# The gate matmuls' input of the RG-LRU branch, split by ScalarE and VectorE instead of GpSimd

**Trace summary.** How to read it: one execution, slowest core, us unless ns; L and a number is a source line. 1 busy time by engine, 2 the same in 40 slices (tenths; PEclk the granted TensorE clock), 3 DMA queues, 4 the chain that set the end, 5 groups by cost and what they waited for, 6 DMA issues and landing times.

```text
span 428.7 us, 6314 instructions; the slowest of 8 cores (422.2 to 428.7 us)
## 1 busy us (share of the span) xinstructions
PE 383.9 (90%) x2424; PEld 333.7 (78%) x2424; DVE 281.6 (66%) x470; ACT 180.9 (42%) x301; POOL 195.3 (46%) x135
## 2 busy tenths in 40 slices
PE   5799999629997996199999999999999999999993
PEld 4578888514873896199998998978998998899981
DVE  2792799499998989991131531144447988887674
ACT  3782102573537900242220132032345866666554
POOL 3899099955379579038700084949524000000000
PEclk9979999957998799589999999999999999999999
DMA  7982613200423364201007999992489999999501
GB/s 165 334 270 99 200 52 143 89 10 0 143 103 98 98 235 155 103 0 50 2 2 244 274 316 339 343 346 103 151 276 307 323 306 328 326 341 335 205 0 49
DMA packets 23068, 77.86 MB, mean 182 GB/s; under 512 B 3680, under 2 KB 4096, under 8 KB 22912
## 3 DMA queue, kind: packets, MB, share of 16 engines
q1 hardware_dynamic: 22176, 74.59, 53.4%
q10 hardware_dynamic: 864, 2.88, 2.0%
HBM read 76.94 MB, written 0.52 MB: 181 GB/s over the span
## 4 chain that ended last, share of the span: by engine, by line
PE 56%; DVE 26%; POOL 5%; DMA 5%; ACT 4%; issue 2%; SPq 1%; DVEq 0%; POOLq 0%; ACTq 0%
PE ps L620 17%; PE ps L1057 7%; PE ps L1085 5%; PE ps L818 5%; PE ps L684 4%; DVE lru_xc L1385 4%; DVE bsum L1490 3%; PE ps L963 3%; PE ps L628 3%; DMA raw_gla<-wstream 3%; POOL w_lo L493 2%; DVE lru_ix L1407 2%; DMA raw_own<-wstream 2%; PE ps L610 2%; PE ps L992 2%
## 5 line engine op out<-in xcount | busy, mean ns | idle before, releaser
L493 POOL TENSOR_TENSOR w_lo<-raw_own,w_hi 128x1024 fp32r<-128x1024 f32 x22 | 58.6, 2662 | 1.8
L488 POOL TENSOR_SCALAR w_hi<-raw_own 128x1024 fp32r<-128x1024 f32 x23 | 32.7, 1421 | 27.1 <-PE ps L610 17.7
L488 POOL TENSOR_SCALAR w_hi<-raw_gla 128x1024 fp32r<-128x1024 f32 x11 | 11.5, 1046 | 52.8 <-DMA raw_gla<-wstream 39.5
L493 POOL TENSOR_TENSOR w_lo<-raw_gla,w_hi 128x1024 fp32r<-128x1024 f32 x11 | 26.0, 2366 | 0.9
L620 PEld LDWEIGHTS ps<-ht,raw_h 128*128 128x128 f32 x208 | 24.6, 190 | 0.6
L620 PE MATMUL ps<-ht,raw_h 128*128 128x130 f32 x208 | 24.9, 274 | 0.0
L1164 ACT ACTIVATE lru_ra<-ps,par 128x512 f32<-128x512 f32 x8 | 5.5, 688 | 45.7 <-PE ps L658 45.7
L628 PE MATMUL ps<-a_hi,w_hi 128*128 128x512 f32 x64 | 20.9, 409 | 0.8 <-DVE lru_xr L1367 0.8
L620 PE MATMUL ps<-h_own,raw_h 128*128 128x130 f32 x64 | 9.4, 316 | 13.4 <-ACT vT L1200 13.4
L628 PE MATMUL ps<-a_lo,w_hi 128*128 128x512 f32 x64 | 20.6, 404 | 0.0
L628 PE MATMUL ps<-a_hi,w_lo 128*128 128x512 f32 x64 | 20.3, 399 | 0.0
(11 more groups left out here) (291 smaller groups left out, 1176.0 us busy)
## 6 DMA issues: line engine op xcount, KB each, us to landing
raw_own<-wstream SPq DMA_DIRECT2D x54, 512.0 KB, 7.4
raw_gla<-wstream SPq DMA_DIRECT2D x39, 512.0 KB, 9.5
raw_h<-wstream SPq DMA_DIRECT2D x28, 512.0 KB, 7.4
x<-xT SPq DMA_DIRECT2D x7, 512.0 KB, 11.2
raw_own<-xtok SPq DMA_DIRECT2D x7, 512.0 KB, 3.3
raw_h<-wstream ACTq DMA_DIRECT2D x4, 512.0 KB, 5.4
mem_raw<-memT SPq DMA_DIRECT2D x1, 1024.0 KB, 6.2
raw_own<-wstream SPq DMA_DIRECT2D x2, 384.0 KB, 9.3
```

The lines of the kernel that those rows point to most:

```text
L488: pool.tensor_scalar(w_hi[:, i % SPLIT, :], raw(n)[:, :], 1.0, 1.0, ALU.mult, ALU.mult).then_inc(s_hi["pool"], 1)
L493: pool.tensor_tensor(w_lo[:, SPLIT_AT[n] % SPLIT, :], raw(n)[:, :], w_hi[:, SPLIT_AT[n] % SPLIT, :].bitcast(F32), ALU.subtract).then_inc(s ...
```

**Timings so far.**

| | before |
|---|---|
| median of 2 runs | 430.01 us (429.26 to 430.75) |
| profiled execution, its own time | 430.59 us |
| its span, slowest core (all cores) | 428.7 us (422.2 to 428.7) |
| busy: PE, PEld | 383.9 us (90%), 333.7 us (78%) |
| busy: DVE, ACT, POOL | 281.6 us (66%), 180.9 us (42%), 195.3 us (46%) |
| mean granted TensorE clock, by core | 0.944 to 0.957 of full speed |
| chain that ended last | PE 56%, DVE 26%, POOL 5%, DMA 5%, ACT 4% |

**Reference program.**

```python
xc = _causal_dwconv(xr, conv_lru_w[l], conv_lru_b[l])          # width 4

def _rglru(xc, w_a, b_a, w_x, b_x, lam):
    xb = xf.reshape(bsz, s, LRU_HEADS, LRU_BLOCK)              # 8 blocks of 64
    r = sigmoid(einsum('bshi,hij->bshj', xb, w_a) + b_a)
    i = sigmoid(einsum('bshi,hij->bshj', xb, w_x) + b_x)
    log_a = -LRU_C * r * softplus(-lam)
    a = exp(log_a)
    mult = sqrt(-expm1(2.0 * log_a))                           # 1 at the first token
    bterm = mult * (i * xf)
    h[t] = a[t] * h[t-1] + bterm[t]                            # associative scan over the sequence
```

**Patch.** The high part of a tile is now one whole-tile pass of ScalarE (`Identity` with an fp32r output), the low part one whole-tile subtraction on VectorE. GpSimd has no part in it, so its list keeps only the weights and the memory. The gate matmuls of both halves wait for the whole tile. On ScalarE the pass for tile 0 stands ahead of all sigmoids, the one for tile 1 behind tile 0's sigmoids and ahead of its tanh, those for tiles 2 and 3 behind the square root of tiles 1 and 2. On VectorE the subtractions stand behind the evacuations named in the diff.

```diff
-            def gate_input(t):
-
-                b = lru[t % 2]
-                pool.wait_ge(s_xc, t + 1)
-                if t >= 2:
-
-                    pool.wait_ge(s_y, t - 1)
-                for half in range(2):
-                    hs = slice(half * HALF, (half + 1) * HALF)
-                    pool.tensor_scalar(b["xc_hi"][:, hs], b["xc"][:, hs], 1.0, 1.0, ALU.mult, ALU.mult).then_inc(s_xch, 1)
-                    pool.wait_ge(s_xch, 2 * t + half + 1)
-                    pool.tensor_tensor(b["xc_lo"][:, hs], b["xc"][:, hs], b["xc_hi"][:, hs].bitcast(F32),
-                                       ALU.subtract).then_inc(s_xcs, 1)
-
-
-            after = {("xr", 2): (gate_weights, lambda: gate_input(0)), ("gk", 0): (lambda: gate_input(1), memory),
-                     ("k", 0): (lambda: gate_input(2),), ("k", 1): (lambda: gate_input(3),)}
+            after = {("xr", 2): (gate_weights,), ("gk", 0): (memory,)}
@@ gates(t, half) @@
-                pe.wait_ge(s_xcs, u + 1)
+                pe.wait_ge(s_xcs, t + 1)
@@ scalar @@
             load_table(ACT.Sigmoid)
+            def round_gate_input(t):
+                act.wait_ge(s_xc, t + 1)
+                if t >= 2:
+
+                    act.wait_ge(s_y, t - 1)
+                b = lru[t % 2]
+                act.activation(b["xc_hi"][:, :], b["xc"][:, :], ACT.Identity).then_inc(s_xch, 1)
+
+            round_gate_input(0)
             for t in range(LRU_TILES):
@@
+                if t == 0:
+                    round_gate_input(1)
                 act.wait_ge(s_sig, 4 * t + 4)
                 act.wait_ge(s_spd, 1)
@@
                 act.activation(b["ts"][:, :], b["ts"][:, :], ACT.Sqrt).then_inc(s_rec, 1)
+                if t in (1, 2):
+                    round_gate_input(t + 1)
@@ vector @@
+            def gate_input_rest(t):
+                b = lru[t % 2]
+                dve.wait_ge(s_xch, t + 1)
+                dve.tensor_tensor(b["xc_lo"][:, :], b["xc"][:, :], b["xc_hi"][:, :].bitcast(F32),
+                                  ALU.subtract).then_inc(s_xcs, 1)
+
@@
                 evacuate_own(("xg", i), xg[:, i, :])
+            gate_input_rest(0)
             branch(1)
@@
                 evacuate_own(("og", i), og[:, i, :])
+            gate_input_rest(1)
             dve.wait_ge(s_marks, 16)
             recurrence(0)
             branch(2)
             evacuate_own(("og", 2), og[:, 2, :])
+            gate_input_rest(2)
@@
                 evacuate_own(("q", j), qq[:, j, :], DK ** -0.5)
+            gate_input_rest(3)
             recurrence(2)
             evacuate(kk[:, 0, :], ("k", 0))
```

**Predicted.** VectorE was taken to set the pace from 47 to 135 us. Direct cost +5.1 us, less 6 us of stretching by GpSimd, plus 2 us given back, made +1 us: 431 us, range 424.5 to 437.

**Effect.** The kernel now needs 1.3% more time.

| | before | changed |
|---|---|---|
| median, in the comparison | 430.91 us (10 runs) | 435.7 us (11 runs) |
| ratio to before, 95% interval | | 1.013 (1.0101 to 1.0159) |
| profiled execution, its time; its span | 430.59; 428.7 us | 436.15; 434.4 us |
| span of all cores | 422.2 to 428.7 us | 427.1 to 434.4 us |
| busy: DVE, ACT, POOL | 281.6, 180.9, 195.3 us | 285.6, 185.1, 177.9 us |

A forecast was written before the change was run, and what follows sets the result against it.

The forecast's parts named there:

- the forecast of a small change: Whole kernel: within 2% of the time before, chance 0.88; faster by over 2% 0.06, slower by over 2% 0.06.
- the 1 us that the sum gave: Whole kernel: +5.1 us direct cost, -6 us stretching removed, +2 us given back, so +1 us, 431 us.
- the slower case that the prediction had named: Whole memory subtraction (4.5 us) and one more weight split (2.4 us) block VectorE's chain, giving about 437 us.
- VectorE sets the pace from 47 to 135 us: Convolutions, tiny operations and recurrences: the chain of waits runs through VectorE almost without a break.
- What VectorE loses by then shifts the rest rigidly: After 135 us: whatever VectorE gains or loses by then moves everything behind it by the same amount.
- The direct price is 5.1 us: VectorE's path: three subtractions 3.7 us, plus about 0.3 and 1.1 us waiting for rounding; tile 1's subtraction is hidden.
- GpSimd's gate work stretches VectorE by about 6 us: Near the four splits: about 1.3, 2.3, 0.5 and 2 us of VectorE stretching go; about 2 us are given back.
- the term of -4 us: VectorE's chain: 6 us of stretching removed, less 2 us given back as GpSimd's other work moves forward.
- The memory's subtraction may slide into the chain of tiny operations: GpSimd's 4.51 us subtraction, before hidden in VectorE's wait, may move beside the tiny operations; part of the 2 us given back.

**Why the prediction was right on the side and the range, and where its sum missed.**

In what follows the "first key tile" is the moment when VectorE begins to evacuate the first tile of k, counted from its first evacuation of the RG-LRU branch. "Stretch" is what VectorE's instructions up to there took beyond the shortest time of the same form.

The prediction was 431 us, about no change, within 424.5 to 437; the changed kernel took 435.7 us against 430.91, ratio 1.013 (1.0101 to 1.0159). The range held it, the forecast of a small change held, and the loss, 5.6 us by the ratio, was bigger than the 1 us that the sum gave. It came close to the slower case that the prediction had named, 437 us, in which more of GpSimd's work slides onto VectorE's chain. Step by step:

- *VectorE sets the pace from 47 to 135 us.* Right. With each of VectorE's four new subtractions done twice, the kernel took 1.0221 times the time before, against 1.013 with them once. That is 3.9 us (give or take 1.8) for three passes of 1.22 us on the path, and the first key tile came 3.8 us later.
- *What VectorE loses by then shifts the rest rigidly.* Only in part. The median core lost 5.9 us up to the first key tile and 3.3 us up to the end, the slowest 8.3 us and 8.3 us.
- *The direct price is 5.1 us, with the subtraction of tile 1 hidden in VectorE's wait for ScalarE.* Right as the bare price. A pass took 1.22 us and a rounding 1.06 us; VectorE waited 0.3 and 0.9 us for the roundings of tiles 0 and 2, and its wait for ScalarE's factors shrank from 5.8 to 4.65 us. That makes four passes, 4.9 us, and 0.1 us of waiting. But the pass for tile 0 was itself stretched, to 3.34 us on the slowest core, which the prediction had not allowed for and which the stretch below holds.
- *GpSimd's gate work stretches VectorE by about 6 us, and taking it away gives these back, less 2 us for what moves forward.* This is the step that failed: the term of -4 us measured +1 us. The stretch of VectorE's instructions up to its evacuation of the first key tile was 26.5 us before and 27.6 us in the median core after, though GpSimd had 17.4 us less to do. The terms by themselves can be read where GpSimd waited at its old places and did nothing there: on five of eight cores the stretch was then 20.9 to 22.3 us. So on such cores the gate work had been worth about 4 us of stretch and not 6, and what moves forward cost some 5 us and not 2 (27.6 against 22.3).
- *The memory's subtraction may slide into the chain of tiny operations.* It did: a tiny operation lasted 4.45 us beside its 4.60 us. But other work had left that part, and on core 4 the stretch between the second evacuation of the branch and the first recurrence even fell, from 15.0 to 12.8 us. What wasn't priced high enough was the other move. The gate inputs in GpSimd's list had worked as a brake: GpSimd stood still until VectorE had convolved a tile, and the splits of the streamed key weights came behind that. Without them these splits start when their DMA lands. The first memory-key split moved from 79.0 to 63.6 us after the first evacuation, and between VectorE's third and fourth evacuation of the branch the stretch went from 3.1 to 9.2 us (both on core 4).

The main cause of the loss is therefore that the change let GpSimd run ahead, into VectorE's chain, so that the 4.9 us of new work on VectorE were not paid for by less stretching: the stretch was 26.5 us before and 27.6 us after. Three runs show it. The kernel before, with nothing changed but that key splits stand ahead of two gate inputs in GpSimd's list, took 1.0116 times the time before (1.0081 to 1.0152), almost the change's own loss. The changed kernel with GpSimd waiting for the convolutions where it had waited before, and with the memory-key splits held until the third recurrence had ended, took 425.94 us, ratio 0.9899 (0.9867 to 0.9932): the stretch fell to 16.7 to 17.8 us with all four subtractions still on VectorE. And the kernel before with that same hold took 427.22 us, ratio 0.9925 (0.9904 to 0.9946): with the order held the same in both, the change costs nothing. Its 4.9 us are there, and are outweighed by 6.4 us less stretching (16.7 against 23.1 us on a typical core).

The most direct test was only half a success. With the changed kernel's GpSimd waiting at its old places and nothing more, the ratio was 1.0096 (1.0061 to 1.0131), not clearly below 1.013: the first key tile came at 85.5 to 86.9 us on five cores, as before the change, but at 92.8 to 92.9 us on the other three, and the slowest core sets the time. Putting GpSimd's starts back was therefore not enough. The loss went on all cores only where the memory-key splits were also held until the third recurrence had ended, 81.4 us after the first evacuation on core 4 against 79.0 before the change.

The trade was thus sized rightly in kind but read from the wrong quantity. Stretching near the removed work was counted as a gain; what counts is how much of GpSimd's work of any sort lies beside VectorE's chain afterwards. Before, the third of the first three memory-key splits began behind the start of the first key tile (core 4: 133.25 against 130.84 us); after, all three lay ahead of it.

Up to the first key tile 5.9 us were lost on the median core, while at the end of the kernel the median core was 3.3 us further from its first evacuation (381.8 and 385.1 us) and the worst 8.3 us (382.7 and 391.0). The changed kernel's cores also differ from each other, 91.7 to 94.6 us at the first key tile, where before they agreed within 0.1 us; the time is that of the slowest. How the measured 5.6 us divide between the common delay and this scatter was not isolated.

On the mechanism of the stretch: a tiny operation of VectorE that meets a GpSimd pass ended with that pass, and wasn't merely slower in proportion (4.45 us for 0.17 us of work). The Trainium skill, page "SBUF — State Buffer", section "SBUF: two separate sides", says that the pair of ports that the two engines share is an exclusive lock: of a GpSimd operation and a VectorE operation that has two inputs in SBUF or runs in a 2-port mode, the one that starts first holds it for its whole instruction, and the other fully blocks. The traces agree for an operation with two inputs, 3.53 us beside 3.59 us before. The 4.45 us beside 4.60 us after were an operation with one input, whose mode no trace here shows. In one place the recorded starts don't go by it: a GpSimd subtraction recorded 0.40 us ahead of a VectorE one took 6.15 us, while VectorE's ran unstretched.

**What to carry to other kernels.**

Where two engines keep each other out of memory, taking work off one is worth nothing until it is known what that engine does with the time: list what stands behind the removed work and what, other than that work, was holding it. If the answer is "a DMA that lands early", pin the follow-up work with a wait on the critical engine's progress; here four waits, the last of them on the end of the third recurrence, turned a ratio of 1.013 into 0.990, and in the kernel before a single one gave 0.9925. Check it on every core, since the same program ran two ways: whether ScalarE's rounding ended 0.5 us or 0.03 us before VectorE needed it went with 6 us at the first key tile.

**What the runs showed of the hardware that was not expected.**

VectorE's operations, where they follow each other without a pause, can keep a GpSimd pass waiting for several of them, although its record starts first. In the changed kernel with GpSimd only waiting at its old places, a GpSimd subtraction that takes 2.39 us elsewhere took 6.15 us on core 0 (118.34 to 124.49 us), while three large operations of VectorE took their bare 1.21 us each up to 122.22 us. The tiny one behind them took 2.27 us and ended at 124.52 us, with GpSimd's. On core 2, where VectorE had paused for ScalarE's rounding, the same GpSimd subtraction took 2.39 us and VectorE's 2.93 us. The first key tile came at 86.9 us on the one core and at 92.9 us on the other, with the same program; 1.1 us of that were there at the fourth evacuation. That the pause made the difference is read from the traces of the eight cores and was not tested.

Not every VectorE operation is stretched. The evacuations of the branch's tiles from PSUM took 1.21 to 1.23 us in both kernels whatever GpSimd did. The reduction of the memory's squares took 3.74 to 3.79 us in the changed kernel, with GpSimd idle beside it on most cores, and 3.83 to 3.88 us before, with GpSimd busy beside nearly all of it. The changed kernel's line of those evacuations (ns min/median/max):

```profile
L1364 DVE TENSOR_TENSOR lru_xr<-ps,rstd x4: 1209/1210/1224, 43.4 to 115.3; 128x1024 f32<-128x1024 f32 x4
```
